# Booked times and order in a two-lane streaming-encoder kernel: copies, bias table, stores, scores, and a norm on pair sums

## The chip, the cores and the metric

The kernel runs on the 8 cores of one Trainium2 chip. Each core takes one of the 8 prompt streams (4096 frames) and one of the 8 running streams (16 frames), with the same weights; the cores don't talk to each other. The metric is the device time of the slowest core in microseconds.

## What is computed

A trunk of two layers over x of 1024 channels. Each layer adds a mixer and then a feed-forward part to x, both on a normed x:

```python
# layer 0: conv_mixers                       # layer 1
p = h @ w_in   # 5 blocks of 512             q, k, v, u, sv = split(h @ w_in)
a = a_val * sigmoid(a_gate)                  # chunk-band attention over 576 keys,
a = dwconv31(a) + a_b                        #   bias by clipped relative distance
a_out = silu(layernorm(a))  # 512 channels   sg = u * (W_s @ layernorm(sv) + b_s)
b_out = g_b * dwconv3(g_c * b_h)             out = concat(att, sg) @ w_out
out = concat(a_out, b_out) @ w_out
# both layers, after the mixer
x += (silu(h @ w_gate) * (h @ w_up)) @ w_down          # hidden width 2816
```

It also returns the last convolution rows and the newest keys and values of each stream.

## The kernel before

**Tiles and lanes.** A prompt stream is cut into 8 tiles of 512 frames, channels on the partitions. Lane A (`lanes[0]`) takes tiles 0, 2, 4, 6, lane B tiles 1, 3, 5, 7, and a third thread takes the 16 running frames. Each goes through the same 96 weight slots per tile (`ws`, a slot being 8 x 128 x 256 weights, 16 matmuls of 128x512 into a pair of PSUM banks): 10 of the input projection, 4 of the output projection, 22 of the first FFN half and 12 of the second, then the same for layer 1. There are four PSUM pairs (`pairs_free`).

**Weights.** A ring of 9 slots in SBUF is filled by POOL's queue (`load_next`, L462). On the first pass the f32 weights `w` are read and cast to bf16 by the DMA, and `touch` (L474) stores each slot back to DRAM as bf16 (`wsc`) on SP's queue; later passes read `wsc`. On the first pass a slot serves all three threads. Later each lane has its own four or five ring buffers and its own loads, three passes each.

**The scheduler.** A list scheduler in Python writes the order of every engine's queue before anything runs. Threads are generators that stop at a `Seg`, which says what the next instructions read, whether they need a PSUM pair or a weight slot, which flags must stand, and after which engine's time they may come (`after`). For each thread the loop (from L1266) works out when its next piece could start, by its own bookings of each instruction's cost (`dcost`, `act`, `mm`, the `us` of a DMA); it takes the earliest, and among those within 0.15 us the one of best rank. A DMA ends, by its booking, 2 us plus `us` behind its issue; one marked `load` also queues behind the other loads (`load_free`). What is booked changes the order alone.

**The places that the change touches.**
- `JIT` (L25): a score group of the attention may be planned up to 3 us ahead of the time that ScalarE is booked to.
- `glu` (L719 on): behind the second pair of convolution inputs, 16 DMAs on SP's queue copy the input within SBUF (`U<-U`) so that the 31 taps lie on partitions; each is booked with 4 us. `conv` waits for them: 64 matmuls against `convW`, for each half p.
- `conv_evac` (L692): ScalarE writes the biased convolution `acv[p]` (f32) and its square `sqc[p]` (bf16); VectorE casts `acv[p]` to `xbf[p]`. `ln_conv` (L665) multiplies the two `xbf` and the two `sqc` by a matrix of 1/512 (`o512`), 2 x 4 products of 128x512, for mean and mean square over the 512 channels; then the normed result goes to `aout`, which the output projection reads.
- `ffn` (L638) sets the flag `late` at its first call by any thread. On it the prologue (L1207 on) loads the relative-position table (1.5 MB) and small constants on SP's queue, and VectorE builds `Bt` (four instructions) and the bias table `Tb` (two). Layer 1 of each thread waits for the flag `Tb`.
- `first_x` (L1191): first loads of x, lane A's on SP's queue, lane B's on POOL's, each booked with 1.8 us.
- `attention` (L889 on): score groups are pieces that need a PSUM pair, with `after=[("act", JIT)]`; VectorE adds the bias, ScalarE takes the exponential, and then the pair is free.

Of the kernel before, what the change touches and what calls it, by code (L numbers as in the profile page):

```python
# [21 lines left out]
KB = 12  # L22
LAG = 24
LAG0 = 3
JIT = 3  # L25
PEB = tuple(range(-4, 4))

ENG = ("pe", "act", "dve", "pool", "sp")
# [263 lines left out]
def build_program(n_tiles=NPT):  # L292
# [22 lines left out]
    with ExitStack() as es:  # L315
# [146 lines left out]
        def load_next(L):  # L462
            while len(L.loaded) < NPS * L.n_tiles and L.bufs:
                g = len(L.loaded)
                nk = slot_k[g % NPS]
                first = g < NPS
                s = L.bufs.pop(0)
                src = (wv if first else wsv)[g % NPS][:, 0:nk, :]
                dma("pool", ring[:, s, 0:nk, :], src, "ring%d" % s, us=(3.5 if first else 1.8) * nk / 8, load=True)
                L.loaded.append(s)  # L470
                if g == NPS - 1:
                    lanes[1].loaded = list(L.loaded)

        def touch(L, sl):  # L474
            g = L.th.pos
            if g == len(stored) and g < NPS:
                nk = slot_k[g]
                dma("sp", wsv[g][:, 0:nk, :], ring[:, sl, 0:nk, :], "st%d" % sl, us=1.8 * nk / 8, load=True)
                stored.append(g)

        def owner(th):
# [154 lines left out]
                residual(L, b, p, sq)  # L636

        def ffn(L, layer, sq):  # L638
            flags.add("late")
            for j in range(11):  # L640
                b = yield from ws(L, h_in(L), list(range(8)))
                act(L.stmp, ps[:, b:b + 2, 0:L.NT], AF.Silu)
                p_release(b)
                b = yield from ws(L, h_in(L), list(range(8)))
                tt(L.hid[:, 2 * j:2 * j + 2, :], ps[:, b:b + 2, 0:L.NT], L.stmp, ALU.mult)
                p_release(b)
            if layer == 1 and not L.smp and L.next is not None:
                dma("sp", L.x3, xp[L.next, :, 6:8, :], "x%d_3" % L.i, us=20.0 if L.next < 4 else 8.0)
                spawn(xnorm(L, L.next, False))
            for p in range(4):  # L650
                b = None
                for si, (k0, nk) in enumerate(((0, 8), (8, 7), (15, 7))):
                    b = yield from ws(L, lambda k: L.hid[:, k, :], list(range(k0, k0 + nk)), first=si == 0, last=si == 2, bank=b)
                if layer == 1 and not L.smp:
                    x2 = L.xT[:, 2 * p:2 * p + 2, :]
                    tt(L.yst[p % 2], ps[:, b:b + 2, :], x2, ALU.add)
                    p_release(b)
                    dma("sp", yp[L.t, :, 2 * p:2 * p + 2, :], L.yst[p % 2], "y%d_%d" % (L.i, p), us=3.5)
                    if p < 3 and L.next is not None:
                        load_x(L, L.next, p)  # L660
                        flags.add(("xl", L.next, p))
                else:
                    residual(L, b, p, sq)

        def ln_conv(L, acv, xbf, sqc, aout, tmp):  # L665
            NT = L.NT
            b, _ = yield Seg([x[:, i, :] for x in xbf + sqc for i in range(2)])
            for h, src in ((0, xbf), (1, sqc)):
                for c in range(4):
                    mm(ps[:, b + h, 0:NT], o512[:, :], src[c // 2][:, c % 2, :], c == 0, c == 3)  # L670
            act(tmp, ps[:, b, 0:NT], AF.Square)
            yield Seg([tmp], psum=False)
            stt(tmp, ps[:, b + 1, 0:NT], 1.0, tmp, ALU.mult, ALU.subtract)
# [18 lines left out]
        def conv_evac(L, b, p, acv, xbf, sqc):  # L692
# [3 lines left out]
                act(acv[p][:, i, :], ps[:, b + i, 0:L.NT], AF.Identity, bias=cabc)  # L696
                act(sqc[p][:, i, :], ps[:, b + i, 0:L.NT], AF.Square, bias=cabc)
            p_release(b)
            yield Seg([acv[p]], psum=False)
            cp("dve", xbf[p], acv[p])  # L700

        def conv3(L, p, z, sc):
            NT = L.NT
# [9 lines left out]
        def lane_l0(L, t):  # L713
# [5 lines left out]
            def glu(p):  # L719
# [16 lines left out]
                if p == 1:  # L736
                    for s in range(4):
                        for j in range(4):
                            dma("sp", L.rep[j][32 * s:32 * s + 32, :], L.aflat[32 * j:32 * j + 32, 8 * s:8 * s + 2152],
                                "rep%d" % L.i, us=4.0, issue=0.7)  # L740

            def conv(p):
                b, _ = yield Seg([L.rep2[p]], flag="convW")
                for i in range(2):
                    c = 2 * p + i
                    for r in range(8):
                        for j in range(4):
                            mm(ps[32 * j:32 * j + 32, b + i, :], convW[:, (c * 4 + j) * 8 + r, :], L.rep[j][:, 544 * c + r:544 * c + r + 512],
                               r == 0, r == 7)
                yield from conv_evac(L, b, p, L.acv, L.xbf, L.sqc)  # L750

            def cslot():
                b = yield from ws(L, inp, list(range(8)))
# [437 lines left out]
        def first_x(L, t, eng):  # L1191
            for p in range(4):
                c2 = slice(2 * p, 2 * p + 2)
                dma(eng, L.xT[:, c2, :], xp[t, :, c2, :], "xi%d_%d" % (L.i, p), us=1.8, load=True)

        dma("sp", vecT[:, :], vec[:, :], "cst")
        memset("dve", o1024[:, :], 1.0 / 1024)
# [9 lines left out]
        def prologue_gen():  # L1207
# [27 lines left out]
            mm(ps[:, b + 1, :], onesf[0:1, :], sbr[0:1, :], True, True)  # L1235
            cp("dve", Bt[:, :, :], ps[:, b + 1, :].rearrange("p (a b) -> p a b", a=4))
            for g in range(4):
                stt(Bt[:, g, :], ps[:, b, g * 128:(g + 1) * 128], vecT[:, VC["slb"] + g:VC["slb"] + g + 1], Bt[:, g, :], ALU.mult, ALU.add)
            p_release(b)
            yield Seg([Vbf, rb8], psum=False)  # L1240
            ts(rb8, rb8, 8.0, None, ALU.mult)
            for g in range(2):
                stt(Tb[:, 4 * g:4 * g + 4, :], raw[:, 4 * g:4 * g + 4, :], 8.0, bcast(rb8[:, 4 * g:4 * g + 4], [[1, 4], [0, 384]]),
                    ALU.mult, ALU.subtract)
            memset("dve", Tb[64:128, :, 0:64], NEG)
            flags.add("Tb")

# [18 lines left out]
        while threads:  # L1266
            cand = []
            for th in threads:
# [12 lines left out]
                if seg.psum:  # L1281
                    b = p_pick()
                    t = max(t, S.free_at(ps[:, b:b + 2, :]))
                for eng, slack in seg.after:
                    t = max(t, S.t[eng] - slack)
                if seg.psum or seg.slot:
# [174 lines left out]
```

How the kernel before makes its waits and increments, by code:

```python
            def emit(handle, eng):  # L1337
                seen = {}
                n = 0
                for fn, waits, sig, inc in S.ops[eng]:
                    for ch, val in waits:
                        v = rank_of[ch][val] if ch in rank_of else S.batches[ch][val]["n"]
                        if seen.get(ch, 0) >= v:
                            continue
                        handle.wait_ge(sems[ch], v)
                        seen[ch] = v
                    ins = fn(handle)
                    if sig in rank_of:
                        n += 1
                        if n in rank_of[sig]:
                            ins.then_inc(sems[sig], 1)
                    elif sig is not None:
                        ins.then_inc(sems[sig], inc)
```

## Time and profile before

| | |
|---|---|
| median of the runs | 3209.93 us (3 runs, 3029.15 to 3421.4) |
| the profiled execution | 3019.33 us; span of its slowest core 3017.6 us |
| cores in it | 3007.4 to 3017.6 us |
| mean granted TensorE clock of the cores | 0.992 to 0.995 |
| busy: TensorE / VectorE / ScalarE / GpSimd | 97% / 37% / 34% / 13% |
| moved by DMA | 453.94 MB, mean 150 GB/s |

The profile shows one execution on its slowest core. Engines are PE (TensorE), PEld (its weight loads), DVE (VectorE), ACT (ScalarE), POOL (GpSimd) and SP (SyncE, here only a DMA queue). A row names what an instruction writes and reads by the program's tiles, `out<-in`; nearly all matmuls stand on one helper line, L437, so tiles tell them apart: `ps<-U,convW` is the convolution, `ps<-U,o` and `ps<-rs,o` the products with a matrix of ones, `ps<-U,kT` the scores, `ps<-hT,ring` and `ps<-U,ring` the projections. Bracketed text, `[3.67 <-DMA U<-U]`, is the idle time of the engine ahead of the row and what ended it. The granted clock is 1.00 at 2.4 GHz and 0.5 at 1.2 GHz.

### The profile page before, as it was taken

The numbers are of one execution on the slowest core, as the hardware profiler recorded it, in microseconds if no ns is written. First come the engines' busy times: TensorE is split into PE (matmuls) and PEld (weight loads), VectorE is DVE, ScalarE is ACT, GpSimd is POOL, SyncE is SP. The second block draws the span as 40 slices with busy tenths as digits, with TensorE's granted clock in tenths as the row PEclk, the third lists the DMA queues.
The fourth block names the chain that finished last, engine by engine and source line by source line (L and its number), as shares of the span: only waits on it lengthen the run. The fifth ranks groups of instructions, "written<-read, shape, count | busy, mean of one in ns | idle before, by whom it ended". The sixth has DMA issues, their size and how long they took to land.

```text
span 3017.6 us, 43548 instructions; the slowest of 8 cores (3007.4 to 3017.6 us)
## 1 busy us (share of the span) xinstructions
PE 2942.1 (97%) x17104; PEld 1391.9 (46%) x17104; DVE 1103.2 (37%) x1446; ACT 1015.8 (34%) x1140; POOL 385.9 (13%) x801
## 2 busy tenths in 40 slices
PE   7999999999999999999999999999999999999999
PEld 3444455444444444444444445444444444544444
DVE  5631143511253224534233423453324242444421
ACT  4431146311133225463222324456123222636410
POOL 1000000000111111111111111111111111111111
PEclk9999999999999999999999999999999999999999
DMA  9867763477973443334656544343564654334444
GB/s 205 184 126 148 139 124 88 98 161 144 241 182 114 149 152 126 127 124 156 190 156 198 164 151 141 120 136 119 187 180 159 193 149 152 130 128 154 129 137 154
DMA packets 125800, 453.94 MB, mean 150 GB/s; under 512 B 18017, under 2 KB 20577, under 8 KB 125474
## 3 DMA queue, kind: packets, MB, share of 16 engines
q0 software_dynamic: 92256, 348.17, 43.1%
q1 hardware_dynamic: 33346, 102.98, 10.8%
q8 instruction: 142, 2.33, 0.3%
q14 instruction: 56, 0.46, 0.1%
HBM read 415.34 MB, written 68.45 MB: 160 GB/s over the span
## 4 chain that ended last, share of the span: by engine, by line
PE 90%; DMA 3%; DVE 2%; ACT 2%; SPq 2%; issue 1%; POOL 0%; DVEq 0%; ACTq 0%; POOLq 0%
PE ps L437 90%; DMA U<-U 2%; SPq L442 2%; ACT U L395 1%; DMA ring<-w 1%; DVE U L408 0%; ACT L395 0%; DMA ring<-wsc 0%; DVE hT L412 0%; DVE U L418 0%; DMA xT<-xp 0%; DVE rs L408 0%; ACT Vb L395 0%; ACT hT L395 0%; DVE Tb L412 0%
## 5 line engine op out<-in xcount | busy, mean ns | idle before, releaser
L437 PE MATMUL ps<-hT,ring 128*128 128x512 bf16 x7680 | 1706.5, 380 | 19.1 <-ACT U L395 6.2
L437 PEld LDWEIGHTS ps<-hT,ring 128*128 128x128 bf16 x7680 | 742.3, 98 | 927.5 <-issue 61.0
L395 ACT ACTIVATE U<-ps 128x1024 f32<-128x1024 f32 (+2 forms) x448 | 430.8, 982 | 1088.6 <-PE ps L437 943.8
L437 PE MATMUL ps<-U,ring 128*128 128x512 bf16 x3328 | 749.9, 379 | 2.6 <-ACT U L395 1.9
L408 DVE TENSOR_TENSOR U<-ps,U 128x1024 bf16<-128x1024 f32 (+2 forms) x240 | 276.1, 1152 | 1035.0 <-PE ps L437 965.1
L442 POOL DMA_DIRECT2D ring<-wsc x576 | 307.2, 533 | 1706.4 <-PE ps L437 1666.7
L437 PEld LDWEIGHTS ps<-U,ring 128*128 128x128 bf16 x3328 | 321.1, 98 | 391.2 <-issue 13.6
L395 ACT ACT_TABLE_LOAD x164 | 210.4, 1283 | 306.9 <-PE ps L437 257.5
L395 ACT ACTIVATE hT<-xT 128x1024 f32<-128x1024 f32 (+1 forms) x118 | 124.3, 1054 | 348.3 <-DVE xT L408 219.4
L408 DVE TENSOR_TENSOR xT<-ps,xT 128x1024 f32<-128x1024 f32 x96 | 117.5, 1224 | 296.3 <-PE ps L437 296.3
L412 DVE SCALAR_TENSOR_TENSOR hT<-rs,vecT,xT 128x512 bf16<-128x512 f32 x256 | 172.3, 746 | 34.9 <-ACT rs L395 32.4
L442 POOL DMA_DIRECT2D ring<-w x96 | 51.0, 535 | 667.6 <-PE ps L437 667.2
L437 PE MATMUL ps<-cat,ring 128*128 128x512 bf16 x512 | 124.5, 387 | 3.5 <-DVE SM L408 3.5
L408 DVE TENSOR_TENSOR ps<-ps,Tb 128x768 f32<-128x768 f32 (+1 forms) x144 | 96.4, 694 | 57.8 <-PE ps L437 55.2
L437 PE MATMUL ps<-ring,hT 128*128 128x256 bf16 x1024 | 116.3, 273 | 0.0
L437 PEld LDWEIGHTS ps<-ring,hT 128*128 128x128 bf16 x1024 | 99.2, 98 | 17.2 <-issue 2.7
L408 DVE TENSOR_TENSOR U<-ps,xT 128x1024 f32<-128x1024 f32 x32 | 39.2, 1225 | 166.5 <-PE ps L437 166.5
L437 PEld LDWEIGHTS ps<-cat,ring 128*128 128x128 bf16 x512 | 50.0, 99 | 65.0 <-issue 9.4
L418 DVE TENSOR_SCALAR U<-ps,vecT 128x1024 f32<-128x1024 f32 x32 | 41.1, 1284 | 100.5 <-ACT U L395 98.2
L437 PE MATMUL ps<-U,convW 128*32 128x512 bf16 x1024 | 64.0, 406 | 11.7 <-DMA U<-U 11.7
L437 PE MATMUL ps<-U,ones 128*64 128x512 bf16 (+1 forms) x480 | 63.3, 302 | 0.0
L437 PE MATMUL ps<-U,Vb 128*64 128x512 bf16 (+1 forms) x480 | 62.2, 299 | 0.0
(140 smaller groups left out, 1105.5 us busy)
## 6 DMA issues: line engine op xcount, KB each, us to landing
ring<-wsc POOLq DMA_DIRECT2D x480, 512.0 KB, 4.0
ring<-wsc POOLq DMA_DIRECT2D x96, 448.0 KB, 3.7
ring<-w POOLq DMA_DIRECT2D x80, 512.0 KB, 7.8
wsc<-ring SPq DMA_DIRECT2D x80, 512.0 KB, 7.0
U<-U SPq DMA_DIRECT2D x128, 134.5 KB, 7.3
yp<-U SPq DMA_DIRECT2D x32, 512.0 KB, 5.6
xT<-xp SPq DMA_DIRECT2D x22, 512.0 KB, 7.0
ring<-w POOLq DMA_DIRECT2D x16, 448.0 KB, 7.2
```

Source lines behind the costliest of these rows:

```text
L395: return e.activation(out=out, in_=in_, func=func, **kw)
L408: return S.add("dve", lambda e: e.tensor_tensor(out=out, in0=in0, in1=in1, op=op), [in0, in1], [out], dcost(in0))
L412: return S.add("dve", lambda e: e.scalar_tensor_tensor(out=out, in0=in0, scalar=scalar, in1=in1, op0=op0, op1=op1), rd, [out], dcost(in0, 1))
L418: return e.tensor_scalar(out=out, in0=in0, scalar1=s1, scalar2=None, op0=op0)
L437: return S.add("pe", lambda e: e.matmul(out, lhsT, rhs, start=start, stop=stop), [lhsT, rhs], [out], c)
L442: return S.dma(eng, lambda e: e.dma_start(out=out, in_=in_), sem, [in_], [out], us, issue, load)
```

## The change

- `JIT` 4 instead of 3; and with `RES`, a score group is planned for the time at which a second PSUM pair is free besides its own, or 2 us later if fewer than two are listed as free.
- `REPUS`: the copies of tiles 2 to 7 are booked with 8 us, those of tiles 0 and 1 with 4 us as before.
- `SKIP`: slots 0 to 3 of a pass are always read from the f32 weights, and aren't stored as bf16.
- The flag `late` is set in lane B's first FFN, at pair j = 4 of 11. The four `Bt` instructions and the building of `Tb`, now eight instructions of one head each, are pieces of their own, each planned behind VectorE's booked time.
- `ln_conv` of the prompt tiles: VectorE adds `acv[0] + acv[1]` into `xbf[0]` and `sqc[0] + sqc[1]` into `sqc[0]`, and 2 x 2 products follow instead of 2 x 4. The casts in `conv_evac` are gone, which is now a plain function.
- Lane B's first x is booked with 3.0 us instead of 1.8.

```diff
@@ -22,7 +22,10 @@
 KB = 12
 LAG = 24
 LAG0 = 3
-JIT = 3
+JIT = 4
+SKIP = 4
+REPUS = 8.0
+RES = True
 PEB = tuple(range(-4, 4))
 
 ENG = ("pe", "act", "dve", "pool", "sp")
@@ -463,7 +466,7 @@
             while len(L.loaded) < NPS * L.n_tiles and L.bufs:
                 g = len(L.loaded)
                 nk = slot_k[g % NPS]
-                first = g < NPS
+                first = g < NPS or g % NPS < SKIP
                 s = L.bufs.pop(0)
                 src = (wv if first else wsv)[g % NPS][:, 0:nk, :]
                 dma("pool", ring[:, s, 0:nk, :], src, "ring%d" % s, us=(3.5 if first else 1.8) * nk / 8, load=True)
@@ -475,7 +478,8 @@
             g = L.th.pos
             if g == len(stored) and g < NPS:
                 nk = slot_k[g]
-                dma("sp", wsv[g][:, 0:nk, :], ring[:, sl, 0:nk, :], "st%d" % sl, us=1.8 * nk / 8, load=True)
+                if g >= SKIP:
+                    dma("sp", wsv[g][:, 0:nk, :], ring[:, sl, 0:nk, :], "st%d" % sl, us=1.8 * nk / 8, load=True)
                 stored.append(g)
 
         def owner(th):
@@ -636,8 +640,9 @@
                 residual(L, b, p, sq)
 
         def ffn(L, layer, sq):
-            flags.add("late")
             for j in range(11):
+                if j == 4 and L.i == 1:
+                    flags.add("late")
                 b = yield from ws(L, h_in(L), list(range(8)))
                 act(L.stmp, ps[:, b:b + 2, 0:L.NT], AF.Silu)
                 p_release(b)
@@ -664,10 +669,15 @@
 
         def ln_conv(L, acv, xbf, sqc, aout, tmp):
             NT = L.NT
+            if not L.smp:
+                yield Seg(acv + sqc, psum=False)
+                tt(xbf[0], acv[0], acv[1], ALU.add)
+                tt(sqc[0], sqc[0], sqc[1], ALU.add)
+                xbf, sqc = xbf[0:1], sqc[0:1]
             b, _ = yield Seg([x[:, i, :] for x in xbf + sqc for i in range(2)])
             for h, src in ((0, xbf), (1, sqc)):
-                for c in range(4):
-                    mm(ps[:, b + h, 0:NT], o512[:, :], src[c // 2][:, c % 2, :], c == 0, c == 3)
+                for c in range(2 * len(src)):
+                    mm(ps[:, b + h, 0:NT], o512[:, :], src[c // 2][:, c % 2, :], c == 0, c == 2 * len(src) - 1)
             act(tmp, ps[:, b, 0:NT], AF.Square)
             yield Seg([tmp], psum=False)
             stt(tmp, ps[:, b + 1, 0:NT], 1.0, tmp, ALU.mult, ALU.subtract)
@@ -696,8 +706,6 @@
                 act(acv[p][:, i, :], ps[:, b + i, 0:L.NT], AF.Identity, bias=cabc)
                 act(sqc[p][:, i, :], ps[:, b + i, 0:L.NT], AF.Square, bias=cabc)
             p_release(b)
-            yield Seg([acv[p]], psum=False)
-            cp("dve", xbf[p], acv[p])
 
         def conv3(L, p, z, sc):
             NT = L.NT
@@ -737,7 +745,7 @@
                     for s in range(4):
                         for j in range(4):
                             dma("sp", L.rep[j][32 * s:32 * s + 32, :], L.aflat[32 * j:32 * j + 32, 8 * s:8 * s + 2152],
-                                "rep%d" % L.i, us=4.0, issue=0.7)
+                                "rep%d" % L.i, us=REPUS if t > 1 else 4.0, issue=0.7)
 
             def conv(p):
                 b, _ = yield Seg([L.rep2[p]], flag="convW")
@@ -747,7 +755,7 @@
                         for j in range(4):
                             mm(ps[32 * j:32 * j + 32, b + i, :], convW[:, (c * 4 + j) * 8 + r, :], L.rep[j][:, 544 * c + r:544 * c + r + 512],
                                r == 0, r == 7)
-                yield from conv_evac(L, b, p, L.acv, L.xbf, L.sqc)
+                conv_evac(L, b, p, L.acv, L.xbf, L.sqc)
 
             def cslot():
                 b = yield from ws(L, inp, list(range(8)))
@@ -1191,7 +1199,7 @@
         def first_x(L, t, eng):
             for p in range(4):
                 c2 = slice(2 * p, 2 * p + 2)
-                dma(eng, L.xT[:, c2, :], xp[t, :, c2, :], "xi%d_%d" % (L.i, p), us=1.8, load=True)
+                dma(eng, L.xT[:, c2, :], xp[t, :, c2, :], "xi%d_%d" % (L.i, p), us=1.8 if L.i == 0 else 3.0, load=True)
 
         dma("sp", vecT[:, :], vec[:, :], "cst")
         memset("dve", o1024[:, :], 1.0 / 1024)
@@ -1235,13 +1243,14 @@
             mm(ps[:, b + 1, :], onesf[0:1, :], sbr[0:1, :], True, True)
             cp("dve", Bt[:, :, :], ps[:, b + 1, :].rearrange("p (a b) -> p a b", a=4))
             for g in range(4):
+                yield Seg(psum=False, after=[("dve", 0.0)])
                 stt(Bt[:, g, :], ps[:, b, g * 128:(g + 1) * 128], vecT[:, VC["slb"] + g:VC["slb"] + g + 1], Bt[:, g, :], ALU.mult, ALU.add)
             p_release(b)
             yield Seg([Vbf, rb8], psum=False)
             ts(rb8, rb8, 8.0, None, ALU.mult)
-            for g in range(2):
-                stt(Tb[:, 4 * g:4 * g + 4, :], raw[:, 4 * g:4 * g + 4, :], 8.0, bcast(rb8[:, 4 * g:4 * g + 4], [[1, 4], [0, 384]]),
-                    ALU.mult, ALU.subtract)
+            for h in range(8):
+                yield Seg(psum=False, after=[("dve", 0.0)])
+                ts(Tb[:, h, :], raw[:, h, :], 8.0, rb8[:, h:h + 1], ALU.mult, ALU.subtract)
             memset("dve", Tb[64:128, :, 0:64], NEG)
             flags.add("Tb")
 
@@ -1281,6 +1290,11 @@
                 if seg.psum:
                     b = p_pick()
                     t = max(t, S.free_at(ps[:, b:b + 2, :]))
+                if RES and seg.psum and any(eng == "act" for eng, slack in seg.after):
+                    if len(pairs_free) < 2:
+                        t += 2.0
+                    else:
+                        t = max(t, sorted(S.free_at(ps[:, x:x + 2, :]) for x in pairs_free)[1])
                 for eng, slack in seg.after:
                     t = max(t, S.t[eng] - slack)
                 if seg.psum or seg.slot:
```

## Rows read from the trace of the kernel before

**Rows 1.** page, part 1 (busy us, share, count) and part 4 (shares of the chain)
```profile
PE 2942.1 (97%) x17104; PEld 1391.9 (46%) x17104; DVE 1103.2 (37%) x1446; ACT 1015.8 (34%) x1140; POOL 385.9 (13%) x801
...
PE 90%; DMA 3%; DVE 2%; ACT 2%; SPq 2%; issue 1%; POOL 0%; DVEq 0%; ACTq 0%; POOLq 0%
```

**Rows 2.** waits of TensorE, all: us in total, times, longest us
```profile
PE ps L437 <- DMA U<-U: 11.7, 5, 3.7
PE ps L437 <- ACT U L395: 10.1, 16, 1.4
...
PE ps L437 <- DVE xT L408: 5.2, 2, 4.8
...
PE ps L437 <- DMA ring<-wsc: 2.6, 1, 2.6
```

**Rows 3.** timeline of TensorE: start, us, what [idle before]
```profile
154.87 1.01 PE L437 MATMUL ps<-rs,o 128*128 128x512 bf16 x2 [4.78 <-DVE xT L408]
...
858.50 3.64 PE L437 MATMUL ps<-U,convW 128*32 128x512 bf16 x64 [1.79 <-DMA U<-U]
...
1161.40 3.61 PE L437 MATMUL ps<-hT,ring 128*128 128x512 bf16 x16 [0.61 <-ACT U L395]
...
1527.43 6.26 PE L437 MATMUL ps<-U,convW 128*32 128x512 bf16 x64 [3.67 <-DMA U<-U]
...
1537.19 3.64 PE L437 MATMUL ps<-U,convW 128*32 128x512 bf16 x64
...
2253.46 5.08 PE L437 MATMUL ps<-U,convW 128*32 128x512 bf16 x64 [2.58 <-DMA U<-U]
...
2426.85 5.33 PE L437 MATMUL ps<-U,convW 128*32 128x512 bf16 x64 [2.22 <-DMA U<-U]
```

**Rows 4.** windows: length, then busy us by engine, clock, DMA share, GB/s
```profile
30.70:39.20 8.50, 3.29 (x18) 0.61 (x15) 4.91 (x6) 5.38 (x6) 0.00 (x0) 0.71 1.05 203
39.20:49.80 10.60, 10.60 (x82) 4.98 (x83) 7.82 (x14) 2.93 (x9) 0.00 (x0) 0.75 0.94 191
...
154.80:160.70 5.90, 5.83 (x44) 2.56 (x45) 0.38 (x2) 5.37 (x8) 0.00 (x0) 0.51 0.44 169
...
225.00:300.00 75.00, 75.00 (x490) 36.20 (x489) 12.73 (x15) 10.89 (x17) 5.36 (x11) 1.00 0.75 151
...
780.00:810.00 30.00, 30.00 (x199) 14.45 (x197) 8.50 (x8) 3.17 (x3) 2.12 (x4) 1.00 0.91 270
```

**Rows 5.** chain of waits in order of time: start, us, what
```profile
13.03 26.04 DMA ring<-w
...
1514.78 12.51 DMA U<-U
```

**Rows 6.** page, part 6, DMA issues: count, KB each, median us to landing
```profile
ring<-wsc POOLq DMA_DIRECT2D x480, 512.0 KB, 4.0
...
ring<-w POOLq DMA_DIRECT2D x80, 512.0 KB, 7.8
wsc<-ring SPq DMA_DIRECT2D x80, 512.0 KB, 7.0
U<-U SPq DMA_DIRECT2D x128, 134.5 KB, 7.3
```

**Rows 7.** groups of VectorE's instructions: xcount, busy us, mean ns, idle before
```profile
L408 DVE TENSOR_TENSOR rs<-hT 128x1024 bf16<-128x1024 f32 x24 | 29.3, 1220 | 13.0 <-ACT hT L395 12.9
...
L426 DVE CAST U<-U 128x1024 bf16<-128x1024 f32 x16 | 11.0, 689 | 33.1 <-ACT U L395 33.1
...
L412 DVE SCALAR_TENSOR_TENSOR Tb<-Vb,kT 128x1536 bf16<-128x1536 f32 x2 | 3.4, 1755 | 0.1
```

**Rows 8.** timeline of TensorE, from the ones-products of one tile
```profile
81.50 1.03 PE L437 MATMUL ps<-U,o 128*128 128x512 bf16 x4
...
83.23 0.55 PE L437 MATMUL ps<-SM,ring 128*128 128x16 bf16 x16
```

**Rows 9.** timeline of SP, the first stores of weights
```profile
16.48 22.96 SPq L442 DMA_DIRECT2D wsc<-ring  x4
```

## The prediction

> **What bounds the kernel now.** I read the page's busy shares first: TensorE is busy 97% of the span [rows 1]. A matmul's recorded length overlaps its neighbour's, so this share alone doesn't say how dense the stream is; but the chain that ended last also lies on TensorE for 90% [rows 1], so time can be won in two ways only: fewer matmuls, or shorter waits in the matmul stream. Its idle time is 3017.6 - 2942.1 = 75.5 us, and the table of TensorE's waits says what ended it [rows 2]. The largest single source is the copy DMA that lays the convolution input out again (U<-U), 11.7 us in five waits. The waits on ScalarE's U are short and many (10.1 us in 16): most are projection slots that stand behind a score group's exponential, as the row at 1161.40 shows [rows 3]. The one at 154.87 is the longest of all after the start, 4.78 us for a residual add.
>
> Then the windows and the timeline, for what a wait costs beyond itself. After the wait at 154.87 the granted clock is 0.51 for the next 5.9 us, that is, TensorE's lower level (1.2 instead of 2.4 GHz) nearly throughout [rows 4]. The same 64 convolution matmuls take 3.64 us undisturbed and 6.26, 5.08 and 5.33 us behind waits of 3.67, 2.58 and 2.22 us; behind 1.79 us they stay at 3.64 [rows 3]. So a wait above about 2 us is paid again with 1.4 to 2.6 us. At the start TensorE works 3.29 us of the 8.5 us from 30.7 to 39.2, at a clock of 0.71, while the DMA engines are full, and runs at 0.75 for the 10.6 us behind [rows 4]; the chain of waits in this stretch is one weight load from 13.03 that takes 26.04 us [rows 5].
>
> All of the order is written by the list scheduler in the program, so a changed booking (JIT, REPUS, RES, the us of a DMA) has no price by itself; it moves instructions. I price what the moved wait costs today.
>
> **The change, part by part.**
>
> *Copies booked at 8 us instead of 4 (tiles 2 to 7).* The planner believed that a copy lands 2 + 4 us behind its issue. The median is 7.3 [rows 6], and the last copy of a set took 12.51 us at 1514.78 [rows 5]. The convolution is now planned 4 us later, and another slot of 16 matmuls is put ahead of it. Four of the five waits belong to tiles 2 and later: 1.79 + 3.67 + 2.58 + 2.22 = 10.26 us, none above 4. The slow clock behind three of them adds 2.62 + 1.44 + 1.69 = 5.75 us [rows 3]. At most 16.0 us; at least 0, if planned work slips with the convolution. The row is nearest to the full sum, since the lane's own six slots and the other lane can fill: I take -14. What is late next is the norm and the output projection of that tile, which other slots hide.
>
> *Bias table later and in pieces.* Today the two instructions that build Tb hold VectorE for 2 x 1755 ns [rows 7], directly ahead of the residual add for which TensorE waits 4.78 us [rows 3]. The flag now comes in lane B's first FFN, slot pair 4, and each of eight pieces and four Bt rows is queued by itself. The 1.5 MB table load and three small ones move with it on SP's queue past stores; nobody needs Tb before layer 1. A piece has 384 elements, a quarter of the 1536 that take 1755 ns: 0.44 us if time goes with size, 3.5 us for eight and a fixed part for each, in a stretch of FFN slots where VectorE is busy 12.73 of 75 us [rows 4]; without that cover they would cost what they cost now. Gain: of the wait some 3.5 us (the two instructions' length), of the 5.83 us worked at 0.51 about half, 2.9 less what a remaining short wait keeps. Bounds 0 and 4.78 + 2.9 = 7.7; I take -6.
>
> *Norm by pair sums.* Eight ones-products start at 81.50 and the next work at 83.23 [rows 8]: 0.216 us each. Four go per tile, 32 in all: -6.9 us of TensorE work that nothing hides. VectorE loses 16 casts of 689 ns (11.0 us) and gains eight f32 sums of 1220 ns and eight bf16 sums, which this trace doesn't have; they lie between the cast's 689 ns and the f32 sum's 1220 ns [rows 7]. That is 4.2 to 8.5 us more in all on VectorE, which isn't the bound. On the tile's chain the sums stand behind the second convolution: up to 2 x 1220 - 689 = 1.75 us later, less 0.86 us for four products; other slots hide 0.9 us at all but a few tiles (bound without cover: 8 x 0.9 = 7 us, which would eat the gain). I take -6.
>
> The Trainium skill ("VectorE: DVE Perf Modes", "The perf-mode tier table") gives a tensor_tensor on bf16 data in SBUF twice the fp32 rate; an estimate from its cycle breakdown is about 0.69 us for 1024 elements. By it the late part of the chain is 0.5 us shorter per tile, and the sum stays as it is.
>
> *Four weight stores less, 24 loads wider (SKIP).* Slots 0 to 3 are no longer stored as bf16. The four are issued from 16.48 to 39.4 us, three of them ahead of the fourth slot's arrival [rows 9], while the engines move 203 GB/s: a store of 0.52 MB [rows 6] is 2.6 us of wire, three are 7.7, in the stretch where TensorE waits for the fourth slot. At stake are its 8.50 - 3.29 = 5.2 us of idle and 10.6 x 0.25 = 2.6 us of slow clock [rows 4]; bounds 0 and 7.8, I take -5. The later booking of lane B's x (3.0 for 1.8) only orders work in this same stretch and is in it. In return each lane's three later passes read these four slots as f32: 24 loads of double bytes. The f32 load landed in 7.8 us, in the crowded first pass, the bf16 one in 4.0 [rows 6]. Four per pass start add 2.1 MB; eight at the first change of pass 4.2 MB, 15.5 us at the 270 GB/s moved where the share is already 0.91 [rows 4]. The ring runs four buffers ahead, over 14 us at 3.6 us a slot [rows 3], so most is hidden. Bounds 0 and +15.5; nearer to 0: +3.
>
> The Trainium skill ("DMA: Bandwidth & Descriptors", "Anatomy of one DMA") puts a DMA issued by GpSimd at about 2 us plus its bytes at 436 GB/s: an estimate of 4.4 us for a 1 MB read, against the 7.8 us that the row shows under load. By it the 24 loads would cost nothing and the sum would be 3 us lower.
>
> *Score groups (RES, JIT 4).* A score group now leaves a second PSUM pair free, so the slot behind it need not wait for the exponential. At stake are the 10.1 us on ScalarE's U [rows 2], which I read as scores for the most part. JIT 4 pulls the other way: groups may come 1 us earlier and hold their pair longer. Bounds -9 and +10 (the waits double); I take -4.
>
> **Sum.** -14 - 6 - 6 - 5 + 3 - 4 = -32 us, against this execution's own 3019.33 us (span 3017.6): **2987 us**. The median of the runs shown, 3209.93, stands 6% above this execution, the lowest, 3029.15, 0.3%; the forecast is for an undisturbed execution such as the profiled one.
>
> **Rivals.**
> - *The waits come back elsewhere.* The planner's times drift from the chip's, every order changes downstream, and new waits replace those removed; in effect the bookings don't do what they say. Only the 32 products and part of the start are kept: 3019 - 6 - 3 = 3010. For: less than half of the 75.5 us of idle time is aimed at by any part; the wait on ring<-wsc, for one, is not [rows 2]. Against: the copies' wait recurs at the same place in every pass, which is a booking error and not drift.
> - *Slower: the wide loads delay the copies.* Place: each of the six later pass starts, where 16 copies follow slot 3. Price: 2.1 MB at about 200 GB/s is 10 us; copies that land some 8 us later than the 10 us now booked cost 8 + 2.6 us of slow clock, six times 64 us, less the 21 us of the other gains and with the 14 lost: 3019 + 64 - 21 = 3062. It decides when the lane's four wide loads are still in flight at the issue of its copies. Against: the copies follow slot 3's use, so its own loads have landed.
> - *Slower: starved scores.* If pairs are rarely free, attention stretches until a lane has nothing to fill with: the waits on U double, and the last tile's 20 groups each wait the 2 us that RES books, of which the other lane hides some 10: 3019 - 28 + 10 + 30 = 3031. Against: the wait behind scores is 0.61 us [rows 3], so pairs do come free.
> - *Faster still.* The new order also closes untouched waits (about 20 us of those left), with all bounds on the good side: 3019 - 47 - 20 = 2952.
>
> **How the numbers follow.** Forecast 0.58, own range 2972 to 3003; waits back elsewhere 0.22; wide loads 0.08; starved scores 0.05; faster still 0.07. Two per cent (about what a measurement of this kernel can tell from no change) is 60 us: below 2959 or above 3080. Only the last case reaches the first (0.06), only a worse form of the loads the second (0.04); within 0.90. Eight in ten lie from 2962 to 3035.
>
> **What would show it.** Right: no wait on U<-U from tile 2 on, and 64 convolution matmuls at 3.64 us there; no 4.8 us wait near 155; 32 fewer ones-products; idle between 30 and 40 us below 3 us; TensorE's waits in all near 55 us. Wrong: waits on ring<-w at pass starts, longer landing of U<-U there, or new waits above 2 us with a clock of about 0.5 behind them.

## The result, and the profile after

| | before | after |
|---|---|---|
| median of the runs | 3119.54 us (4 runs, 3025.63 to 3421.4) | 3059.02 us (4 runs, 2998.62 to 3568.28) |
| the profiled execution | 3019.33 us | 3000.1 us |
| cores in it | 3007.4 to 3017.6 us | 2985.4 to 2998.5 us |
| mean of the eight spans | 3014.6 us | 2990.4 us |

The ratio is 0.9909 [0.9881, 0.9938]: about 27 us less, inside 2%. The median lies 59 us above the profiled execution because in two of the four executions (3117.94 and 3568.28 us) one die had a granted clock of 0.95 or 0.81, for a cause that no run here shows; the ratio is made without them.

The page of after, parts 1 and 4 (busy us, share, count; shares of the chain), beside [rows 1]:

```profile
PE 2933.1 (98%) x17072; PEld 1388.0 (46%) x17072; DVE 1108.3 (37%) x1452; ACT 1017.2 (34%) x1140; POOL 386.1 (13%) x801
...
PE 92%; DMA 4%; DVE 2%; ACT 1%; SPq 1%; issue 1%; POOL 0%; DVEq 0%; ACTq 0%; POOLq 0%
```

There are 32 matmuls less (17104 to 17072), and TensorE idles 2998.5 - 2933.1 = 65.4 us on this core, 61.7 us in the mean of the eight cores, against 75.5 and 76.2 before. The means over cores, here and below, are worked out from the trace of each core. In each trace two of the eight cores lack some 300 of the matmul records; over the other six the idle time of the whole span is within 1.5 us of the means given.

TensorE's waits, all: us in total, times, longest us, beside [rows 2]:

```profile
PE ps L440 <- ACT hT L398: 10.7, 11, 2.6
...
PE ps L440 <- DVE hT L415: 6.4, 3, 3.9
PE ps L440 <- DMA U<-U: 5.9, 3, 2.1
PE ps L440 <- ACT U L398: 5.7, 7, 1.3
PE ps L440 <- DMA ring<-wsc: 4.0, 4, 2.0
PE ps L440 <- DVE ring L411: 2.7, 1, 2.7
...
PE ps L440 <- DVE xT L411: 0.7, 2, 0.4
```

The copies' share is halved (11.7 to 5.9 us), the waits behind ScalarE's U fell from 16 to 7, the residual add's from 5.2 to 0.7 us. Other rows grew: `ACT hT`, the norm of a tile that waits for its input (5.1 before), `DVE hT` (2.7 before), `DMA ring<-wsc` (2.6 before), and `DVE ring`, which is new.

The timeline of TensorE at the places of [rows 3], and where there are new waits (start, us, what, idle before; the row at 932.55 is cut off where the stretch asked for ends):

```profile
109.11 5.30 PE L440 MATMUL ps<-hT,ring 128*128 128x512 bf16 x16 [2.71 <-DVE ring L411]
...
146.74 0.59 PE L440 MATMUL ps<-rs,o 128*128 128x512 bf16 x2 [0.29 <-DVE xT L411]
...
932.55 3.82 PE L440 MATMUL ps<-hT,ring 128*128 128x512 bf16 x9 [3.90 <-DVE hT L415]
...
1233.00 0.25 PE L440 MATMUL ps<-U,ones 128*64 128x128 bf16 x2 [1.29 <-ACT U L398]
...
1440.77 0.59 PE L440 MATMUL ps<-hT,o 128*128 128x512 bf16 x2 [2.15 <-ACT hT L398]
...
1525.52 7.10 PE L440 MATMUL ps<-U,convW 128*32 128x512 bf16 x128
...
2245.51 7.10 PE L440 MATMUL ps<-U,convW 128*32 128x512 bf16 x128
...
2416.30 8.79 PE L440 MATMUL ps<-U,convW 128*32 128x512 bf16 x128 [2.11 <-DMA U<-U]
```

At 1525.52 and 2245.51 the convolution, both halves now in one piece of 128, starts without a wait and takes 7.10 us, a little less than 2 x 3.64 us; one wait of 2.11 us is left near 2416. The residual add's wait is 0.29 us instead of 4.78.

The windows of [rows 4] at the start and at the first change of pass (length, then busy us of PE, PEld, DVE, ACT, POOL with counts, granted clock, DMA share, GB/s):

```profile
30.70:39.20 8.50, 5.96 (x49) 2.46 (x48) 7.19 (x10) 6.54 (x9) 0.00 (x0) 0.80 1.04 177
39.20:49.80 10.60, 10.60 (x86) 5.38 (x85) 9.10 (x18) 2.37 (x8) 0.00 (x0) 1.00 0.60 133
...
780.00:810.00 30.00, 30.00 (x192) 14.43 (x191) 7.55 (x8) 3.46 (x4) 2.21 (x5) 1.00 1.00 233
```

At the start TensorE works 2.7 us more in the first window, and behind it at 1.00 instead of 0.75. That this comes of the stores is shown further on, where they alone are held back. At the change of pass the DMA engines' share is 1.00 instead of 0.91.

Groups by line and tile (xcount, busy us, mean ns, idle before), beside [rows 7, 8]:

```profile
L411 DVE TENSOR_TENSOR U<-U 128x1024 bf16<-128x1024 f32 x8 | 9.8, 1222 | 37.2 <-ACT U L398 37.2
L411 DVE TENSOR_TENSOR rs<-rs,U 128x1024 bf16<-128x1024 bf16 x8 | 5.5, 684 | 0.0
L422 DVE TENSOR_SCALAR Tb<-Vb,kT 128x384 bf16<-128x384 f32 x8 | 2.8, 413 | 0.1
L440 PE MATMUL ps<-U,o 128*128 128x512 bf16 x16 | 4.8, 379 | 0.0
```

### The profile page after: what moved, and what is told of

It is laid out like the page before. It is cut to its first block, busy times and chain, and to the rows that moved or that the text cites. A ratio compares the mean times of both kernels' runs of the same rounds, so it can differ in the third digit from the quotient of the medians.

```text
span 2998.5 us, 43471 instructions; the slowest of 8 cores (2985.4 to 2998.5 us)
## 1 busy us (share of the span) xinstructions
PE 2933.1 (98%) x17072; PEld 1388.0 (46%) x17072; DVE 1108.3 (37%) x1452; ACT 1017.2 (34%) x1140; POOL 386.1 (13%) x801
## 3 DMA queue, kind: packets, MB, share of 16 engines
q1 hardware_dynamic: 32770, 100.89, 10.8%
HBM read 427.93 MB, written 66.36 MB: 165 GB/s over the span
## 4 chain that ended last, share of the span: by engine, by line
PE 92%; DMA 4%; DVE 2%; ACT 1%; SPq 1%; issue 1%; POOL 0%; DVEq 0%; ACTq 0%; POOLq 0%
PE ps L440 92%; DMA xT<-xp 2%; DMA U<-U 1%; SPq L445 1%; ACT U L398 1%; DVE U L411 0%; DMA ring<-wsc 0%; DVE U L421 0%; ACT hT L398 0%; DVE hT L415 0%; DVE rs L411 0%; ACT cat L398 0%; ACT rs L398 0%; DVE ps L411 0%; ACT L398 0%
## 5 line engine op out<-in xcount | busy, mean ns | idle before, releaser
L398 ACT ACTIVATE U<-ps 128x1024 f32<-128x1024 f32 (+3 forms) x448 | 434.0, 981 | 1130.6 <-PE ps L440 924.5
L440 PEld LDWEIGHTS ps<-U,ring 128*128 128x128 bf16 x3328 | 319.7, 98 | 386.8 <-issue 11.7
L445 POOL DMA_DIRECT2D ring<-wsc x552 | 294.7, 534 | 1568.2 <-PE ps L440 1524.5
L445 POOL DMA_DIRECT2D ring<-w x120 | 63.7, 533 | 743.5 <-PE ps L440 722.6
L411 DVE TENSOR_TENSOR U<-ps,xT 128x1024 f32<-128x1024 f32 x32 | 39.2, 1224 | 141.1 <-PE ps L440 141.1
## 6 DMA issues: line engine op xcount, KB each, us to landing
ring<-wsc POOLq DMA_DIRECT2D x456, 512.0 KB, 3.7
ring<-w POOLq DMA_DIRECT2D x104, 512.0 KB, 7.2
wsc<-ring SPq DMA_DIRECT2D x76, 512.0 KB, 5.0
yp<-U SPq DMA_DIRECT2D x32, 512.0 KB, 5.9
xT<-xp SPq DMA_DIRECT2D x22, 512.0 KB, 8.1
```

Of the source, the lines that this page charges most:

```text
L398: return e.activation(out=out, in_=in_, func=func, **kw)
L411: return S.add("dve", lambda e: e.tensor_tensor(out=out, in0=in0, in1=in1, op=op), [in0, in1], [out], dcost(in0))
L440: return S.add("pe", lambda e: e.matmul(out, lhsT, rhs, start=start, stop=stop), [lhsT, rhs], [out], c)
L445: return S.dma(eng, lambda e: e.dma_start(out=out, in_=in_), sem, [in_], [out], us, issue, load)
```

## The experiments

Theory: each part does at its place what its term says, and the terms add. Rival: the parts remove waits that come back elsewhere, so that alone they win what together they don't. Within it the two halves of SKIP stand apart: stores that are spared at the start, and reloads that are wider later. Each part was put alone on the kernel before, two were taken out of the changed kernel, and SKIP's halves were separated.

Timed ratios stand against the kernel before, which was timed with each set of runs. "Profiled" is the mean of the eight spans in the profiled execution, and "idle" TensorE's idle time in it. "All" is the mean of the eight spans over all executions from which the ratio is made, with their number, and "against before" its difference from the same mean of the kernel before in the same set: 3015.6 us over 23 executions for a1 to a4x, 3019.8 over 11 for a5 and the u runs, 3020.9 over 8 for the c and v runs. Twice the standard error of such a difference is 1.7 to 3.0 us. Single executions of one kernel lie up to 8 us apart (3003.4 to 3011.7 in a3_table), and the kernel before is 5 us slower in the later sets, so where the columns disagree the last but one counts.

| run | what | profiled, us | idle, us | all, us | against before, us | ratio |
|---|---|---|---|---|---|---|
| before | | 3014.6 | 76.2 | see above | | |
| after | | 2990.4 | 61.7 | 2989.9 (2) | | 0.9909 [0.9881, 0.9938] |
| a1_sums | before + pair sums | 3003.8 | 76.0 | 3002.2 (8) | -13.4 | 0.9943 [0.9917, 0.9970] |
| a2_copies | before + copies at 8 us | 3003.4 | 66.8 | 3001.0 (8) | -14.6 | 0.9933 [0.9906, 0.9959] |
| a3_table | before + late table in pieces | 3004.5 | 70.7 | 3007.8 (8) | -7.8 | 0.9965 [0.9939, 0.9992] |
| a4x_skip | before + SKIP, x at 3.0 us | 3021.5 | 78.8 | 3021.5 (6) | +5.9 | 1.0016 [0.9989, 1.0043] |
| a5_scores | before + RES, JIT 4 | 3011.2 | 69.2 | 3011.8 (7) | -8.0 | 0.9969 [0.9951, 0.9986] |
| u2_copies | after, copies at 4 us | 3002.9 | 71.4 | 3003.0 (4) | -16.8 | 0.9954 [0.9937, 0.9971] |
| u4_skip | after, SKIP 0 | 2989.0 | 59.3 | 2987.1 (4) | -32.7 | 0.9880 [0.9861, 0.9900] |
| u4w_wide | after, stores kept, reloads wide | 3000.6 | 67.2 | 2997.7 (4) | -22.0 | 0.9941 [0.9919, 0.9963] |
| c_after | after again | 2994.8 | 64.0 | 2994.3 (5) | -26.6 | 0.9898 [0.9874, 0.9922] |
| c_u4 | u4_skip again | 2988.2 | 58.4 | 2987.4 (3) | -33.5 | 0.9873 [0.9838, 0.9908] |
| v1_held | SKIP 0, four stores held back | 2984.8 | 57.7 | 2984.8 (5) | -36.1 | 0.9865 [0.9838, 0.9892] |
| v2_held_rep | v1, tile 1's copies at 8 us too | 2990.6 | 61.6 | 2991.2 (6) | -29.7 | 0.9887 [0.9865, 0.9910] |

The excerpts of code below are cut; `...` stands where lines, or parts of one, are left out.

### The pair sums alone

The sums in `ln_conv` and the missing casts in `conv_evac`, as in the change's own diff, on the kernel before:

```diff
+                tt(xbf[0], acv[0], acv[1], ALU.add)
+                tt(sqc[0], sqc[0], sqc[1], ALU.add)
...
-            cp("dve", xbf[p], acv[p])
```

> The kernel before with the pair sums alone (half of the ones-products, casts gone, two sums on VectorE). Theory 1, each part does what its term says: 32 matmuls fewer, 6 to 7 us off the span (ratio 0.998), idle time of TensorE as before. Theory 2, the planner's new order decides and waits come back elsewhere: the 6.9 us of products are gone, but TensorE's idle time changes by 5 us or more, in places that the norm doesn't touch.

The mean span falls by 13.4 us (10.8 in the profiled execution). Half of this norm's products with a matrix of ones are gone (`ps<-U,o`, 48 to 16), worth 6.8 us in the mean of the cores; the idle time stays (76.2 to 76.0 us). So the later norm costs TensorE nothing, as was costed. The other 6.6 us are more than the executions scatter by; where they are won isn't shown.

### The copies' booking alone, and taken out

```diff
-                                "rep%d" % L.i, us=4.0, issue=0.7)
+                                "rep%d" % L.i, us=REPUS if t > 1 else 4.0, issue=0.7)
```

> The kernel before with the copies of tiles 2 to 7 booked at 8 us alone. Theory 1: the waits on U<-U from 850 us on go (about 10 us of idle and 5 us of slow clock), span 12 to 16 us shorter, ratio 0.995. Theory 2: U<-U waits fall, but others of like size stand up behind them (norm, output projection), span within 4 us of before.

> The changed kernel with the copies booked at 4 us again. Theory 1, the copies' term holds inside the whole change: waits on U<-U behind 850 us return with 8 to 11 us of idle and 3 to 5 us of slow clock, span 11 to 16 us longer than the changed kernel's. Theory 2, the waits that the changed kernel has in their place (behind the first half of the norm's products, 2.1 to 2.6 us each at 552, 1440 and 2160 us) go when the copies' do come back: span within 5 us of the changed kernel's.

Alone it wins 14.6 us. Taken out of the changed kernel it costs 12.5 us by the profiled executions, and 9.8 us when each is set against the kernel before of its own set (-16.8 and c_after's -26.6). TensorE's waits (us, times, longest), first the kernel before with this line alone, then the changed kernel without it:

```profile
PE ps L438 <- DMA U<-U: 1.4, 1, 1.4
```

```profile
PE ps L440 <- DMA U<-U: 22.4, 7, 5.6
```

And the row of the second that answers to the one at 1525.52 in the changed kernel:

```profile
1528.13 8.55 PE L440 MATMUL ps<-U,convW 128*32 128x512 bf16 x128 [5.64 <-DMA U<-U]
```

The booking does what it says: the convolution goes behind other slots. Within the whole change it wins some 5 us less than alone, at the edge of what these executions can tell. Nor is all that it moves won: `DVE hT` waits 6.2 us in the mean of the cores in a2_copies (2.5 before), the 3.9 us near 932 in the changed kernel; the projection there comes before its normed input.

### The table alone

```diff
-            flags.add("late")
...
+                if j == 4 and L.i == 1:
+                    flags.add("late")
...
+                yield Seg(psum=False, after=[("dve", 0.0)])
+                ts(Tb[:, h, :], raw[:, h, :], 8.0, rb8[:, h:h + 1], ALU.mult, ALU.subtract)
```

> The kernel before with the later flag and the Bt and Tb instructions in pieces alone. Theory 1: no wait of 4.8 us near 155, span 6 us shorter. Theory 2: the work that now stands in that place makes other waits between 60 and 200 us, whose sum stays at 7 us as in the kernel before; span within 2 us.

The mean span falls by 7.8 us (10.1 in the profiled execution, the second shortest of the eight). The row of this kernel that answers to 154.87 of [rows 3]:

```profile
149.88 0.59 PE L437 MATMUL ps<-rs,o 128*128 128x512 bf16 x2 [0.29 <-DVE xT L408]
```

In the mean of the cores the idle time from 60 to 200 us falls from 7.3 to 4.1 us, and the time at TensorE's lower clock in this stretch from 6.8 to 0.9 us. Work done at that level takes twice as long, so half of the 5.9 us is won: 3.2 + 3.0 = 6.2 us at the place itself, an estimate from these numbers. The other 1.6 us are within the differences of executions.

### SKIP alone, taken out, and in halves

```diff
-                first = g < NPS
+                first = g < NPS or g % NPS < SKIP
...
+                if g >= SKIP:
...
-                ... us=1.8, load=True)
+                ... us=1.8 if L.i == 0 else 3.0, load=True)
```

> The kernel before with four slots never stored and always read as f32, and lane B's first x booked at 3.0 us. Theory 1: the start is 5 us shorter (idle and slow clock from 30 to 50 us), the reloads cost 0 to 3 us near 800 to 860 us: span 2 to 5 us shorter. Theory 2: the start gains less than 2 us since lane B's x and not the stores set it, and waits on ring<-wsc or U<-U near 840 us take as much back: span within 3 us, or longer.

Alone it doesn't win: +5.9 us, ratio 1.0016. The idle time (mean of the cores) moves in both directions: 17.8 to 15.0 us in the first 60 us, 10.3 to 14.9 us from 600 to 960 us. On this base the copies, still booked with 4 us, take the largest part of the loss: the waits on them go from 12.9 to 15.3 us in the mean of the cores, the norms' from 6.4 to 6.7, and the time at TensorE's lower clock from 39.3 to 46.9 us. To separate the two, in the changed kernel SKIP was set to 0, and in a second one the four slots were stored although their reloads stayed wide:

```diff
-SKIP = 4
+SKIP = 0
```

> The changed kernel with all slots stored and reloaded as bf16 again, lane B's x still booked at 3.0 us. Theory A, the wide reloads cost more than the four stores: idle from 600 to 960 us falls from 12.4 to about 8 us and the slow clock with it, the start grows by at most 3 us, span 4 to 8 us shorter than the changed kernel's. Theory B, the booking of lane B's x made the loss: span within 2 us of the changed kernel's or longer.

```diff
-                if g >= SKIP:
+                if g >= 0:
```

> The changed kernel with the four slots stored again though nobody reads the stores; the wide reloads stay. This takes away the saving and leaves its price. Theory A: the first 60 us have 3 us more idle time than in the changed kernel (15.2, mean of the cores), and from 600 us on nothing changes; span 2 to 5 us longer. Theory B: the stores cost nothing at the start since x for lane B comes ahead of them; span within 1 us of the changed kernel's.

These two were timed beside each other: 0.9880 without SKIP, 0.9941 with the wide reloads and all stores. So the wide reloads cost 10.6 us by the mean spans of four executions each, 17 us by the medians of the slowest core (2992.42 to 3009.37). From there to the changed kernel only the four stores go: -22.0 to -26.6, that is 4.6 us won, each against the kernel before of its own set.

Where the reloads cost is seen at the second change of pass. The chain in order of time (start, us, what), from 1400 to 1450, first of the changed kernel:

```profile
1425.79 13.69 DMA xT<-xp
...
1439.57 1.06 ACT hT L398
...
1440.77 9.40 PE ps L440 x35
```

and of the kernel without SKIP, where TensorE is the whole chain:

```profile
1399.84 50.31 PE ps L440 x254
```

What the DMA queues did from 1420 to 1440 (count, KB each, median us to landing), with SKIP and without:

```profile
ring<-w POOLq DMA_DIRECT2D x4, 512.0 KB, 9.3
...
xT<-xp SPq DMA_DIRECT2D x1, 512.0 KB, 13.7
```

```profile
ring<-wsc POOLq DMA_DIRECT2D x6, 512.0 KB, 4.6
...
xT<-xp SPq DMA_DIRECT2D x1, 512.0 KB, 6.7
```

The load of the next tile's x stands among four wide weight loads and takes 13.7 us instead of 6.7. This is not one core's chance: over the eight cores of each profiled execution with wide reloads (after, c_after, u4w_wide) this load takes 7.8 to 15.8 us, in those without (u4_skip, c_u4, v1_held) 5.8 to 9.0; TensorE waits behind the norm here in 19 of the 24 core traces with them and in none of the 24 without. On the core shown, TensorE waits 2.15 us for the norm that reads it, up to 1440.77, and works the next 9 us at a granted clock of 0.81:

```profile
1441.00:1450.00 9.00, 9.00 (x35) 3.68 (x34) 0.00 (x0) 4.91 (x5) 0.53 (x1) 0.81 0.50 175
```

With all stores as well, at the first change of pass, both the x load and the copies come late (the kernel of the halves, timeline of TensorE):

```profile
822.95 0.67 PE L440 MATMUL ps<-hT,o 128*128 128x512 bf16 x2 [3.59 <-ACT hT L398]
...
875.01 8.53 PE L440 MATMUL ps<-U,convW 128*32 128x512 bf16 x128 [3.93 <-DMA U<-U]
```

Without SKIP there is neither of the two waits on the core shown. The changed kernel and the one without SKIP were then run a second time, beside each other:

> The changed kernel once more, beside the kernel before and the next three on one chip: ratio 0.991 to 0.993 to the kernel before (25 us shorter).

> The changed kernel with all slots stored and reloaded as bf16, once more, beside the changed kernel on one chip. Theory A, the wide reloads cost more than the stores spare: 4 to 10 us shorter than the changed kernel. Theory B, saving and price cancel: within 3 us of it.

0.9898 [0.9874, 0.9922] and 0.9873 [0.9838, 0.9908]: the intervals of the ratios overlap, but the mean spans don't. In this second pair the five executions with SKIP lie from 2992.3 to 2995.7 us, the three without from 2986.8 to 2988.2: as a whole SKIP costs 6.9 us, about what it costs alone (5.9). The x booking of 3.0 us wasn't tried by itself; with it and all stores in place (c_u4) the idle time of the first 60 us is 18.8 us, against 17.8 before, so it doesn't help the start.

### The scores alone

```diff
-JIT = 3
+JIT = 4
+RES = True
...
```

(Left out is the rule itself, as in the change's diff.)

> The kernel before with the rule for score groups alone (a second free pair, JIT 4). Theory 1: waits on ScalarE's U fall by about 4 us and those on VectorE's U with them, span 4 us shorter, ratio 0.999. Theory 2, the groups come later and waits behind them come back elsewhere: TensorE's idle time behind 960 us stays within 2 us of the 28.7 us that the kernel before has there (mean of the cores).

The mean span falls by 8.0 us. (The two profiled executions differ by 3.4 only, but they are of different sets.) At the place, behind 960 us, the idle time falls from 28.7 to 18.7 us in the mean of the cores. TensorE's waits of this kernel on its slowest core:

```profile
PE ps L438 <- DMA U<-U: 19.4, 7, 5.1
PE ps L438 <- ACT hT L396: 12.2, 11, 4.5
...
PE ps L438 <- ACT U L396: 7.3, 8, 1.6
```

The waits behind ScalarE's U halve in number (16 to 8); those on the copies, with the old booking, are 19.4 us on this core. In the mean of the cores they are as before (12.9 and 13.1 us): one core's waits on DMA say little.

### A version that keeps the gain of both

If the spared stores win at the start and the wide reloads lose later, the four stores should be kept but come later. They were held back until the first input copy of tile 0 is issued, with SKIP 0:

```diff
-                    dma("sp", wsv[g][:, 0:nk, :], ring[:, sl, 0:nk, :], "st%d" % sl, us=1.8 * nk / 8, load=True)
+                if g < 4:
+                    held.append((g, sl, nk))
+                else:
+                    store(g, sl, nk)
...
+                            while held:
+                                store(*held.pop(0))
```

> As the run before, but the stores of slots 0 to 3 are held back: they stand on SP's queue behind the first of the copies of tile 0, at some 44 us, when the first seven slots have landed and the DMA engines are busy about half. If the stores cost by standing ahead of lane B's x and slot 3, the start gets the saving (4 us of idle and 6 us of slow clock in the first 60 us) without the wide reloads: 5 to 8 us shorter than the run with the stores in place, 2975 to 2983 us. If the stores cost wherever they stand, the copies of tile 0 land later and the convolution near 63 us waits 3 us or more: no gain.

It is the fastest: 0.9865 [0.9838, 0.9892], mean span 2984.8 us, against 2987.4 without SKIP and 2994.3 as changed in the same set of runs. In the first 60 us the idle time is 16.1 us (18.8 with the stores in place, 16.0 as changed) and the time at TensorE's lower clock 1.3 us (8.1 and 1.7), and the reloads are narrow. Only the stores differ from c_u4, so it is they that cost at the start: 2.7 us of idle time and half of the 6.8 us at the lower clock, an estimate of 6.1 us there. The span keeps 2.6 of it, as from 60 to 200 us the idle time is 2 us longer. One wait has grown, 4.05 us where the changed kernel has 2.00:

```profile
85.86 8.79 PE L440 MATMUL ps<-U,convW 128*32 128x512 bf16 x128 [4.05 <-DMA U<-U]
```

These are the copies of tile 1, still booked with 4 us. Booking them with 8 us as well should close it:

```diff
-us=REPUS if t > 1 else 4.0
+us=REPUS if t > 0 else 4.0
```

> As the run before, with the copies of tile 1 booked at 8 us too. The convolution of tile 1 waits 2 to 3.6 us near 84 us for its copies, with a slow clock behind it. If the booking is what sets these waits, this one goes too: 2 to 5 us shorter than the run before. If the planner has nothing to fill with so early, a wait of like length stands elsewhere before 200 us: same span.

It didn't help: 6.4 us more in the mean span. The timeline of TensorE from 60 to 200 us:

```profile
72.66 9.86 PE L440 MATMUL ps<-U,convW 128*32 128x512 bf16 x128 [6.27 <-DMA U<-U]
...
146.10 3.42 PE L440 MATMUL ps<-U,ring 128*128 128x512 bf16 x8 [3.91 <-ACT U L398]
...
165.59 9.45 PE L440 MATMUL ps<-hT,ring 128*128 128x512 bf16 x32 [3.90 <-DVE ring L411]
```

The wait at 85.86 is gone. Two new ones stand in this stretch, and the one behind `DVE ring` has grown from 2.7 to 3.9 us: the idle time goes from 9.7 to 13.7 us. This is the rival "the waits come back elsewhere" in small. It fits a first pass on which one slot serves all threads, so that a piece that is put off holds the others up and little work can be put in between; no run tests this reading.

## Why the prediction was right or wrong

**The level and the range were wrong.** The step that failed is the sentence that stands the forecast beside "an undisturbed execution such as the profiled one" and no other. The predicted time and its range are for the median of the runs, and the table before showed a median 6% above the profiled execution (3209.93 against 3019.33 us). The range was made from the terms and rivals of the change alone, so its upper end, 3035, left out what that table showed. In its place, two of the four executions took 3117.94 and 3568.28 us, and the median came out at 3059.02. The profiled execution, 3000.1 us, lies inside the prediction's own range of 2972 to 3003, and the six executions of c_after have a median of 3003.76: the miss is one of which executions the median met, not of the kernel.

**The effect** was forecast well, in part by luck: 32 us of 3019.33 is a ratio of 0.9894, inside the measured [0.9881, 0.9938], and c_after won 26.6 us. Within 2% was right. But the sums and the scores won twice what was taken for them, the wide reloads cost more than three times as much, and the whole wins less than its parts; these misses offset each other.

**The rivals.** The terms measured alone add to -13.4 - 14.6 - 7.8 + 5.9 - 8.0 = -37.9 us, against -26.6 for the whole. So the terms don't add: some 11 us of what the parts win alone, three tenths, don't come through together, about twice what the scatter of these means allows. "The waits come back elsewhere" is thus right in part: there are new waits at 109.11 and 932.55, and 1.29 us at 1233 and twice more. That these waits are the 11 us is not shown; of the parts only the copies and SKIP were taken out again, and the copies then count 9.8 us for 14.6. The prediction's sum took no such loss. "Starved scores" is ruled out by a5_scores. "The wide loads delay the copies" had the right cause, and in a4x_skip and u4w_wide a right victim, but with waits of up to 3.9 us at a pass start and not 10.6; with the copies booked at 8 us the main victim is the x load, which no part of the prediction named.

**The terms**, forecast against runs:

| term | forecast, us | measured, us | from |
|---|---|---|---|
| copies | -14 | -14.6; -9.8 | alone; taken out |
| table | -6 | -7.8, of it 6.2 at the place | alone |
| sums | -6 | -13.4, of it 6.8 products | alone |
| stores at the start | -5 | -4.6; -2.6 | u4w_wide to c_after; c_u4 to v1_held |
| wide reloads | +3 | +10.6 | u4_skip to u4w_wide |
| scores | -4 | -8.0 | alone |

- *Copies*: right in mechanism, and in size when alone; the rows taken were one core's own (10.26 us of wait, 5.75 us of slow clock).
- *Table*: the wait fell by 4.5 us where 3.5 was taken; the pieces take 413 ns (0.44 was worked out from the 1755 ns row).
- *Sums*: the products came as worked out (6.8 us); that as much again was won is not explained. The bf16 sum takes 684 ns, the lower of its two bounds. The Trainium skill ("VectorE: DVE Perf Modes", "The perf-mode tier table") led to an estimate of 0.69 us; the trace agrees.
- *Stores*: sparing them wins 4.6 us, about what was taken, and holding them back 2.6 us of the span with some 6 us at the start itself. The mechanism was right; nothing here shows this term wrong.
- *Wide reloads*: mis-sized by 8 us. The step that failed here is "The ring runs four buffers ahead", "so most is hidden". It is nearly true of the ring's own waits (4.0 us on `ring<-wsc`, 2.6 before), but the wide loads fill the DMA engines (share 1.00 from 780 to 810) and slow the other queue's x load. The bound of 15.5 us held; the value was taken too near to nothing. The larger gains of the sums and the scores offset it, so the sum doesn't show it.
- *Scores*: right in mechanism, and half of what was won: the idle time behind 960 us fell by 10 us and the span by 8.0. JIT 4 and RES weren't tried apart.

The Trainium skill ("DMA: Bandwidth & Descriptors", "Anatomy of one DMA") led to an estimate of 4.4 us for such a read, by which the wide loads would be free. The four at 1420 to 1440 took 9.3 us and those of the whole kernel 7.2, so here the measurement decides against it.

**Signs named ahead.** Right: 32 matmuls less; the wait near 155; an idle time of 8.50 - 5.96 = 2.54 us from 30.7 to 39.2; from tile 2 on, convolutions at 7.10 us without a wait, but for two near 860 (1.81 us) and 2416 (2.11 us). Wrong: TensorE's waits in all, read as its idle time, are 62 us in the mean and not near 55 (the rows of the wait table add to 59 on the core shown), and there are new ones above 2 us. Of the signs of being wrong, the copies' landing rose from 7.3 to 8.0 us in the median, but it is 7.4 in c_after, so it says little.

## What to carry to other kernels

A booking in a planner is worth about the wait that it moves, and that can be read beforehand; set it by the landing time in the trace, and only where there is other work to put in between. Parts that each win alone needn't add: here they sum to 38 us, and the whole wins 27. One profiled execution is too few to price a part of some us: take all timed executions, against the kernel before of the same set. A transfer that is made wider must be priced for everything that is in flight beside it, on the other queues too, and not only for the buffer that it fills. And a range for a median has to hold what the runs shown already do, not only the profiled execution.

## What the runs showed of the hardware that was not expected

Four f32 weight loads of POOL's queue and one x load of SP's queue in the same 20 us stretched the x load from 6.7 to 13.7 us, though it is a separate queue and the mean rate from 1400 to 1441 was only 175 GB/s:

```profile
1400.00:1441.00 41.00, 38.85 (x188) 17.42 (x185) 17.58 (x19) 11.08 (x12) 5.84 (x11) 1.00 0.74 175
```

The page counts 512.0 KB for a wide load as for a narrow one, that is, what it writes; it reads twice that (the page's bytes read from DRAM rise from 415.34 to 427.93 MB, 24 loads of 0.52 MB more). So the rate in GB/s falls while the share rises (233 at 1.00 from 780 to 810 us, 270 at 0.91 in [rows 4]): with such loads the share tells how full the engines are, and the rate doesn't.
